# Expert routing that names its first eight experts from 64 sums, whole-row gathers throughout, and one place for the load of w_ple_gate

## The chip, the cores and the metric

The kernel runs as one program on all 8 cores of a Trainium2 chip. Every core handles 32 of the 256 tokens and reads all the weights it needs from the device's memory. The metric is the device time in microseconds of the slowest core. Engines are named as in the profile: PE is TensorE, DVE is VectorE, ACT is ScalarE, POOL is GpSimd, SP is SyncE. All data are float32.

## The reference

One decoder layer, D = 1024, with 256 tokens. The part that matters here comes after both attention branches and LN1, which give h:

```
q = (h @ peer_w_q).reshape(T, 8 heads, 2, 128)
s_half = einsum('thpd,hpnd->thpn', q, sub_keys)          # 2 x 128 scores a head
top_s, top_i = top_k(s_half, 16)
cand_s = top_s[:, :, 0, :, None] + top_s[:, :, 1, None, :]   # 16 x 16 sums
best_s, best_pos = top_k(cand_s, 16)
experts = (top_i[0] * 128 + top_i[1]) at best_pos ; gates = softmax(best_s)
a = h . u_tab[experts] ; out = sum(gates * gelu(a) * v_tab[experts])
r = alpha * h + out
x = LN2(r + sigmoid(r @ w_ple_gate + b) * (p @ w_ple_proj))
```

Each token has 8 heads x 16 experts, and each expert has a row of u and a row of v of 1024 numbers, looked up in tables of 16384 rows.

## The kernel before

Each core's 32 tokens stand on 128 partitions as four groups of 32: group c holds the heads 2c and 2c + 1 and the columns 256c to 256c + 255 of every row that is not split by heads. The two heads of a group are called e = 0 and e = 1. So a core does 32 gathers (`GATHERS`), the first 16 for e = 0 and the others for e = 1; each takes for each partition one row of the table `uv`, in which u and v of an expert stand side by side (8 KB a row, 1 MB a gather). Eight buffers `uv0` to `uv7` (`SLOTS`) lie over weights that are no longer needed then: the first four over `pwq0`, the others over `pwq1`.

Weights are loaded by SP, in a fixed order and each after a semaphore that says that its place is free (lines 299 to 327). The last of them are `pwq0` and `pwq1` (4 pieces each, the query weights of e = 0 and e = 1), and behind them, once the mix product has been computed (`mix_full`), the first three of the eight pieces of `w_ple_gate` (`PLE_EARLY = 3`, line 327). After that SP only writes the output. All these loads go through one hardware queue, in order.

GpSimd (lines 330 to 364) issues the gathers. Gather g = 0, 8 and 16 wait for the first, second and third signal `experts_ready`. The first four also wait for the first query product (`pq_full` 1), the next four for the second (`pq_full` 2), and from the ninth on each waits until the values of gather g - 8 have been multiplied (`values_done`), as it takes its buffer. The last gather (`LATE = 1`) is split: one gather of 128 half rows brings u, another v, by indices 2e and 2e + 1 that VectorE makes (`half_row`), each with a semaphore of its own. Behind the gathers GpSimd issues the other five pieces of `w_ple_gate` and the four of `w_ple_proj`.

TensorE computes the queries of e = 0 from `pwq0`, turns them, multiplies them by the sub keys (line 559, `sims_full` 1), then does the same for e = 1 from `pwq1` (`sims_full` 2). VectorE routes in the loop from line 869: for each e it finds the best 16 of 128 scores in both lists (`top16`: MAX8, MATCH_REPLACE8, FIND_INDEX8, again MAX8 and FIND_INDEX8), adds them to 256 sums (line 878), takes the best sums and names the experts (`name_experts`). For e = 0 this is done in two halves of eight, so that the first eight gathers can start after the first half. For e = 1 it is one piece.

Then, for each gather, VectorE takes the dot product of the u half with h (line 930), ScalarE the gelu, VectorE builds a diagonal matrix (line 920), and TensorE adds the v half into a bank (line 574). After the last of them come r (line 937), two transposes, the product with `w_ple_gate` (piece by piece as it arrives, line 384), the sigmoid, the product with `w_ple_proj` (line 590, four pieces), LN2 (lines 598 to 961) and the output.

The places that the change touches are the constants, the issue order of SP and GpSimd, one wait of TensorE and VectorE's routing.

Of the kernel before, what the change touches and what calls it, by code (L numbers as in the profile page):

```python
# [21 lines left out]
P = 128  # L22
D = 1024
# [25 lines left out]
LATE = 1  # L49
EXPERTS_FROM = (0, TK // 2, TK)  # L50
PLE_EARLY = 3
# [52 lines left out]
def memory(nc):  # L104
# [65 lines left out]
    r = put("cand2", [P, 2, TK * TK], r)  # L170
    r = put("best", [P, 2, TK], r)
# [6 lines left out]
    r = put("expert_last", [P, LATE], r)  # L178
    r = put("half_row", [P, 2, LATE], r, U32)
# [60 lines left out]
    "late_experts_ready out_written values_done dve_step").split()  # L240
# [18 lines left out]
def program(nc, io):  # L259
# [15 lines left out]
    with ExitStack() as ctx:  # L275
# [3 lines left out]
        v_in = [ctx.enter_context(nc.semaphore(f"late_v{i}_in")) for i in range(LATE)]  # L279
# [18 lines left out]
        def _(sp):  # L298
            def load(name, pieces=None):
                steps = m[name].shape[1] // PIECES[name]  # L300
                for i in range(PIECES[name]) if pieces is None else pieces:
                    k = slice(i * steps, (i + 1) * steps)
                    sp.dma_start(m[name][:, k], io[name][:, k]).then_inc(loaded[name][i], 16)
# [22 lines left out]
            sp.wait_ge(s["mix_full"], 1)  # L326
            load("w_ple_gate", range(PLE_EARLY))

# [5 lines left out]
        def _(pool):  # L334
# [8 lines left out]
            for g in range(GATHERS - LATE):  # L343
# [23 lines left out]
        def _(pe):  # L367
# [354 lines left out]
        def _(dve):  # L722
# [109 lines left out]
            def top16(pairs):  # L832
# [14 lines left out]


            def name_experts(e, lo, hi):

                n, these = hi - lo, slice(lo, hi)
                dv.done(nc.vector.tensor_scalar(m["bab"][:, e, 0, these], m["bpos"][:, e, these], 4, None, ALU.logical_shift_right))
                dv.done(nc.vector.tensor_scalar(m["bab"][:, e, 1, these], m["bpos"][:, e, these], TK - 1, None, ALU.bitwise_and))
# [3 lines left out]
                grid = [P, 2, n, TK]  # L857
                eq = m["eq"][:, e, 0:2 * n, :].rearrange("p (s k) a -> p s k a", s=2)
                dv.done(nc.vector.tensor_tensor(eq, m["babf"][:, e, :, these].unsqueeze(3).to_broadcast(grid),
                                                iota16.unsqueeze(1).unsqueeze(1).to_broadcast(grid), ALU.is_equal))  # L860
                dv.wait(dve)
                dv.done(nc.vector.tensor_tensor(eq, eq, m["topf"][:, 2 * e:2 * e + 2, :].unsqueeze(2).to_broadcast(grid), ALU.mult))
# [8 lines left out]
            for e in range(2):  # L871
                dve.wait_ge(s["sims_full"], e + 1)
                two = slice(2 * e, 2 * e + 2)
                top16([(ps[ROUTE_BANKS[e][2]][:, i * NK:(i + 1) * NK], m["sims2"][:, 2 * e + i, :], m["topv"][:, 2 * e + i, :],
                        m["topi"][:, 2 * e + i, :]) for i in range(2)])
                dv.done(nc.vector.tensor_copy(m["topf"][:, two, :], m["topi"][:, two, :]))
                grid = [P, TK, TK]
                dv.done(nc.vector.tensor_tensor(m["cand"][:, e, :].rearrange("p (a b) -> p a b", a=TK),
                                                m["topv"][:, 2 * e, :].unsqueeze(2).to_broadcast(grid),
# [181 lines left out]
```

## Time and profile before

| | us |
|---|---|
| three runs | 246.78, 247.78, 248.17 |
| median | 247.78 |
| the profiled execution | 247.58 |
| its span on the slowest core (core 5) | 245.5 |
| spans of all cores | 242.4 to 245.5 |

| engine, core 5 | busy us | share |
|---|---|---|
| PE | 155.5 | 63% |
| DVE | 89.7 | 37% |
| POOL | 46.1 | 19% |
| ACT | 41.5 | 17% |

The core moves 78.72 MB, 321 GB/s on the mean of the span. Busy is the time in which an instruction of the engine ran; DMA shares are those of the 16 DMA engines that serve one core. A row of a timeline gives start, duration, engine, line, operation, what it writes and reads, and in brackets how long the engine had been idle before it and what it was waiting for. GpSimd's rows for DMAs are the time of their issue, not of the transfer.

### The profile page before, as it was taken

Reading aid. Unit: us, or ns where it says so; the run is one execution under the profiler, and the core shown is the slowest. Engines: PE = TensorE matmul, PEld = TensorE weight load, DVE = VectorE, ACT = ScalarE, POOL = GpSimd, SP = SyncE. Lnnn points to the kernel's source line nnn. Section 1 sums busy time; section 2 is a strip of 40 time slices with the busy share of each in tenths; the row PEclk is TensorE's granted clock in tenths of the full one; section 3 lists DMA queues with packets and bytes.
Section 4 is the critical chain, followed back from the end, with each engine's and each line's share of the span. In section 5 each row is a group of like instructions: output and inputs, shape, how many; then the busy total and the mean of one; then the engine's idle time right before and its main releaser. Section 6 shows DMA issues by size and latency. Waiting matters only on the chain.

```text
span 245.5 us, 3054 instructions; the slowest of 8 cores (242.4 to 245.5 us)
## 1 busy us (share of the span) xinstructions
PE 155.5 (63%) x1253; PEld 71.4 (29%) x1253; DVE 89.7 (37%) x267; ACT 41.5 (17%) x111; POOL 46.1 (19%) x48
## 2 busy tenths in 40 slices
PE   0599999999999999759950053433333333333593
PEld 0373343854365465334520010100000000000152
DVE  3000300500000422130699874556555556453504
ACT  2006000330012354310140310000000000000313
POOL 0000000000000000000047053355335554900000
PEclk9996588888888888686875555555555555555568
DMA  6999999999989999999979999999999999999980
GB/s 178 251 352 331 332 336 353 364 339 331 359 312 348 328 330 352 335 344 342 325 226 327 312 330 343 342 340 354 347 346 336 331 347 354 331 332 295 352 306 29
DMA packets 10277, 78.72 MB, mean 321 GB/s; under 512 B 1172, under 2 KB 1300, under 8 KB 2836
## 3 DMA queue, kind: packets, MB, share of 16 engines
q1 hardware_dynamic: 4472, 41.30, 49.9%
q0 software_dynamic: 5792, 37.23, 45.2%
q8 instruction: 10, 0.16, 0.2%
q14 instruction: 3, 0.02, 0.0%
HBM read 78.39 MB, written 0.13 MB: 320 GB/s over the span
## 4 chain that ended last, share of the span: by engine, by line
PE 43%; DMA 39%; POOL 6%; DVE 6%; issue 4%; ACT 1%; POOLq 0%; DVEq 0%
DMA uv<-uv_dram,expert 25%; PE bank L374 15%; PE bank L384 12%; DMA w_ple_proj<-w_ple_proj_dram 11%; POOL uv L336 4%; PE bank L400 4%; DMA head<-head_dram 3%; PE bank L390 2%; PE bank L406 2%; PE bank L454 2%; PE bank L462 2%; PE bank L574 1%; POOL w_ple_gate L362 1%; POOL w_ple_proj L364 1%; PE bank L488 0%
## 5 line engine op out<-in xcount | busy, mean ns | idle before, releaser
L574 PE MATMUL bank<-uv,w_diag 128*32 128x256 f32 x256 | 34.4, 634 | 69.4 <-DVE w_diag L920 69.4
L336 POOL DMA_INDIRECT uv<-uv_dram,expert x31 | 38.7, 1249 | 165.9 <-DVE expert L866 124.3
L930 DVE SCALAR_TENSOR_TENSOR uv<-uv,h_rep 128x1024 f32<-128x1024 f32 x32 | 39.1, 1225 | 32.9 <-DMA uv<-uv_dram,expert 32.8
L574 PEld LDWEIGHTS bank<-uv,w_diag 128*32 128x32 f32 x256 | 6.6, 141 | 96.8 <-DVE w_diag L920 96.6
L704 ACT ACTIVATE act_gelu<-act 128x1 f32<-128x1 f32 x32 | 6.5, 203 | 83.6 <-DVE uv L930 83.6
L374 PE MATMUL bank<-w_k,head 128*128 128x512 f32 x32 | 19.1, 771 | 0.0
L374 PE MATMUL bank<-w_v,head 128*128 128x512 f32 x32 | 17.0, 699 | 0.0
L400 PE MATMUL bank<-head 128*128 128x288 f32 x32 | 9.8, 474 | 9.0 <-DMA head<-head_dram 9.0
L920 DVE TENSOR_SCALAR w_diag<-made,act_gelu,gates 128x32 f32<-128x32 f32 x32 | 13.1, 410 | 6.6 <-ACT act_gelu L704 6.5
L374 PEld LDWEIGHTS bank<-w_k,head 128*128 128x128 f32 x32 | 7.8, 246 | 11.9 <-issue 11.9
L384 PE MATMUL bank<-pwq,hT 128*32 128x256 f32 x128 | 10.3, 487 | 0.3 <-DMA pwq<-pwq_dram 0.3
L400 PEld LDWEIGHTS bank<-head 128*128 128x128 f32 x32 | 7.1, 225 | 11.2 <-DMA head<-head_dram 9.0
L374 PEld LDWEIGHTS bank<-w_v,head 128*128 128x128 f32 x32 | 7.0, 222 | 9.1 <-issue 9.1
L781 DVE RECIPROCAL small<-small 128x1 f32<-128x1 f32 x1 | 0.2, 164 | 24.4 <-ACT small L657 24.4
L384 PE MATMUL bank<-w_gate,head 128*32 128x256 f32 x128 | 9.1, 437 | 0.0
L759 DVE TENSOR_SCALAR mask<-bank,head 128x256 f32<-128x256 f32 x1 | 0.5, 484 | 21.3 <-ACT rows L608 21.3
L250 DVE TENSOR_TENSOR rope_tmp<-k,head 128x64 f32<-128x64 f32 x4 | 0.7, 222 | 16.6 <-ACT k L608 16.6
L384 PEld LDWEIGHTS bank<-pwq,hT 128*32 128x32 f32 x128 | 4.8, 135 | 5.5 <-issue 2.1
L384 PE MATMUL bank<-w_ple_gate,rT 128*32 128x256 f32 x64 | 5.8, 543 | 0.4 <-ACT rT L608 0.4
L384 PE MATMUL bank<-w_out,mergedT 128*32 128x256 f32 x64 | 5.7, 536 | 0.5 <-ACT mergedT L608 0.5
L384 PEld LDWEIGHTS bank<-w_gate,head 128*32 128x32 f32 x128 | 4.7, 123 | 4.2 <-issue 1.2
L406 PE MATMUL bank<-rows 4*128 4x512 f32 x8 | 5.1, 784 | 0.0
(221 smaller groups left out, 165.9 us busy)
## 6 DMA issues: line engine op xcount, KB each, us to landing
w_gate<-w_gate_dram SPq DMA_DIRECT2D x2, 4096.0 KB, 35.7
pwq<-pwq_dram SPq DMA_DIRECT2D x8, 1024.0 KB, 17.0
w_out<-w_out_dram SPq DMA_DIRECT2D x4, 1024.0 KB, 19.5
w_br<-w_br_dram SPq DMA_DIRECT2D x2, 2048.0 KB, 19.1
w_ple_gate<-w_ple_gate_dram POOLq DMA_DIRECT2D x5, 512.0 KB, 22.9
w_k<-w_k_dram SPq DMA_DIRECT2D x2, 1024.0 KB, 14.9
w_q<-w_q_dram SPq DMA_DIRECT2D x1, 2048.0 KB, 22.1
w_cq<-w_cq_dram SPq DMA_DIRECT2D x1, 2048.0 KB, 26.9
```

What stands on the lines that cost most here:

```text
L336: pool.indirect_dma_start(out=dst, out_offset=None, in_=table, in_offset=bass.IndirectOffsetOnAxis(ap=index, axis=0)).then_inc(arrived, 16)
L374: last = nc.tensor.matmul(ps[bank + n][:, 0:cols], m["xT"][:, k, n * P:(n + 1) * P], m[name][:, k, :], start=(k == 0), stop=(k == KD - 1))
L384: last = nc.tensor.matmul(tile(bank, c, at, at + cols), stationary(k), m[name][:, begin + k, c * cols:(c + 1) * cols], start=(first and k ...
L390: return nc.tensor.transpose(ps[bank][0:width, at:at + P], x, ident)
L400: last = nc.tensor.matmul(ps[n][:, 0:CKR], m["xT"][:, k, n * P:(n + 1) * P], m["w_ckv"][:, k, :], start=(k == 0), stop=(k == KD - 1))
L406: nc.tensor.matmul(ps[4 + i][:, :], m["rows4"][:, R_SEL:R_SEL + P], m["rows4"][:, i * 512:(i + 1) * 512], start=True, stop=True).then_inc( ...
L454: last = nc.tensor.matmul(ps[c // 2][:, c % 2 * T:(c % 2 + 1) * T], m["w_kv_up"][:, k, c * P:(c + 1) * P], m["ckvT"][:, k, :], start=(k == ...
L462: last = nc.tensor.matmul(ps[2 + n][:, 0:W], m["ckvT"][:, k, n * P:(n + 1) * P], m["w_kv_up"][:, k, W:2 * W], start=(k == 0), stop=(k == K ...
L574: last = nc.tensor.matmul(tile(7, c, 0, DQ), m["w_diag"][:, g % WE, :], m[f"uv{g % SLOTS}"][:, D + c * DQ:D + (c + 1) * DQ], start=(g == 0 ...
L704: nc.scalar.activation(m["act_gelu"][:, g:g + 1], m["act"][:, g:g + 1], ACT.Gelu).then_inc(s["gelu_ready"], 1)
L920: nc.vector.tensor_scalar(m["w_diag"][:, g % WE, :], tok, m["act_gelu"][:, g:g + 1], m["gates"][:, g:g + 1], ALU.mult, ALU.mult).then_inc( ...
L930: nc.vector.scalar_tensor_tensor(out=u, in0=u, scalar=1.0, in1=m["h_rep"][:], op0=ALU.mult, op1=ALU.mult, accum_out=m["act"][:, g:g + 1]). ...
```

## The change

For e = 0 the routing first takes the top eight of each list, adds them to 8 x 8 = 64 sums (`few`), takes the eight best of these with their indices and names these experts, with masks of 8 in place of 16 (`name_experts(..., side=8)`). After that it finds places 9 to 16 of both lists, makes the 256 sums, removes the eight best from them by value, and finds and names the second eight. For e = 1 the same steps as before run in nearly the same order. The function `top16` becomes `top8` and `next8`.

The last gather takes whole rows as all others do, on the third signal of `experts_ready`, so `half_row`, `expert_last`, two semaphores and TensorE's wait on one of them go. SP no longer loads pieces of `w_ple_gate`; GpSimd issues all eight behind the last gather, after a wait for `mix_full`.

```diff
-            sp.wait_ge(s["mix_full"], 1)
-            load("w_ple_gate", range(PLE_EARLY))
...
-            for g in range(GATHERS - LATE):
+            for g in range(GATHERS):
                 if g in EXPERTS_FROM:
                     pool.wait_ge(s["experts_ready"], EXPERTS_FROM.index(g) + 1)
...
-            halves = io["uv"].rearrange("e (w d) -> (e w) d", w=2)
-            pool.wait_ge(s["late_experts_ready"], 1)
-            for w in range(2):
-                for i in range(LATE):
-                    g = GATHERS - LATE + i
-                    pool.wait_ge(s["values_done"], g - SLOTS + 1)
-                    gather(m[f"uv{g % SLOTS}"][:, w * D:(w + 1) * D], halves, m["half_row"][:, w, i:i + 1],
-                           (uv_in[g % SLOTS], v_in[i])[w])
-
-            for k in range(PLE_EARLY, KD):
+            pool.wait_ge(s["mix_full"], 1)
+            for k in range(KD):
                 pool.dma_start(m["w_ple_gate"][:, k], io["w_ple_gate"][:, k]).then_inc(loaded["w_ple_gate"][k], 16)
...
-                if g >= GATHERS - LATE:
-                    pe.wait_ge(v_in[g - GATHERS + LATE], 16)
...
-            def top16(pairs):
+            def top8(pairs):
                 for src, _, vals, _ in pairs:
                     dv.done(nc.vector.max(vals[:, 0:8], src))
                 dv.wait(dve)
-                for src, rest, vals, idx in pairs:
+                for src, _, vals, idx in pairs:
+                    dv.done(nc.vector.max_index(idx[:, 0:8], vals[:, 0:8], src))
+
+            def next8(pairs):
+                for src, rest, vals, _ in pairs:
                     dv.done(nc.vector.match_replace(rest, vals[:, 0:8], src, LOWEST))
-                    dv.done(nc.vector.max_index(idx[:, 0:8], vals[:, 0:8], src))
                 dv.wait(dve)
                 for _, rest, vals, _ in pairs:
                     dv.done(nc.vector.max(vals[:, 8:16], rest))
...
+            def sums_of(e, out, side):
+                grid = [P, side, side]
+                dv.done(nc.vector.tensor_tensor(out.rearrange("p (a b) -> p a b", a=side),
+                                                m["topv"][:, 2 * e, 0:side].unsqueeze(2).to_broadcast(grid),
+                                                m["topv"][:, 2 * e + 1, 0:side].unsqueeze(1).to_broadcast(grid), ALU.add))
...
-            def name_experts(e, lo, hi):
+            def name_experts(e, lo, hi, side=TK):
...
+                top8(lists)
+                if e == 0:
+                    few = m["few"][:]
+                    sums_of(e, few, 8)
+                    dv.wait(dve)
+                    dv.done(nc.vector.tensor_copy(m["topf"][:, two, 0:8], m["topi"][:, two, 0:8]))
+                    top8([(few, None, best, bpos)])
+                    dv.wait(dve)
+                    name_experts(e, 0, TK // 2, 8)
+                next8(lists)
                 dv.done(nc.vector.tensor_copy(m["topf"][:, two, :], m["topi"][:, two, :]))
+                sums_of(e, cand, TK)
+                dv.wait(dve)
                 if e == 0:
+                    next8(products)
+                    name_experts(e, TK // 2, TK)
                 else:
-                    top16([(cand, cand2, best, bpos)])
+                    top8(products)
+                    next8(products)
                     name_experts(e, 0, TK)
-
-            last = slice(TK - LATE, TK)
...
-            nc.vector.tensor_scalar(m["half_row"][:, 1, :], m["expert_last"][:], 2.0, 1.0, ALU.mult,
-                                    ALU.add).then_inc(s["late_experts_ready"], 1)
```

## Rows read from the trace of the kernel before

**Rows 1.** Span and mean granted TensorE clock of three cores.
```profile
core 0: 244.1 us, clock 0.730
...
core 4: 242.7 us, clock 0.676
core 5: 245.5 us, clock 0.672
```

**Rows 2.** The page, the span in 40 slices: GB/s, core 5.
```profile
GB/s 178 251 352 331 332 336 353 364 339 331 359 312 348 328 330 352 335 344 342 325 226 327 312 330 343 342 340 354 347 346 336 331 347 354 331 332 295 352 306 29
```

**Rows 3.** The chain that ended last, core 5: start, us, what.
```profile
214.28 25.94 DMA w_ple_proj<-w_ple_proj_dram
...
240.26 0.47 PE bank L590 x8
...
241.44 0.40 PE bank L598 x2
```

**Rows 4.** Windows, core 5: PE, PEld, DVE, ACT, POOL; the last three are PEclk, DMA share, GB/s.
```profile
124.00:126.00 2.00, 1.18 (x14) 0.34 (x6) 1.86 (x7) 0.66 (x2) 0.57 (x1) 0.81 0.79 281
126.00:128.00 2.00, 1.26 (x24) 0.69 (x24) 1.79 (x9) 1.88 (x3) 1.53 (x2) 0.81 0.67 127
128.00:130.00 2.00, 0.00 (x0) 0.00 (x0) 1.93 (x12) 0.00 (x0) 1.66 (x2) 0.50 0.83 266
132.00:220.00 88.00, 30.04 (x224) 5.83 (x224) 52.35 (x107) 7.65 (x33) 40.33 (x37) 0.50 1.00 339
```

**Rows 5.** The same windows of core 0 (the first) and of core 4 (the second).
```profile
124.00:126.00 2.00, 1.72 (x16) 0.39 (x8) 0.30 (x2) 0.21 (x1) 1.70 (x2) 0.50 1.04 363
...
128.00:130.00 2.00, 0.00 (x0) 0.00 (x0) 1.93 (x13) 0.00 (x0) 1.70 (x2) 0.50 1.04 440
```

**Rows 6.** Timeline of VectorE in the routing, core 5 (the last row of e = 1).
```profile
118.66 0.50 DVE L835 MAX8 topv<-bank 128x8 f32<-128x128 f32 x2 [9.01 <-PE bank L559]
...
120.99 0.28 DVE L845 FIND_INDEX8 topi<-topv,sims 128x8 uint32<-128x128 f32 x1
...
122.11 0.43 DVE L886 MAX8 best<-cand 128x8 f32<-128x256 f32 x1
...
123.60 0.43 DVE L859 TENSOR_TENSOR eq<-babf,made 128x256 f32<-128x256 f32 x1
...
124.97 0.17 DVE L866 SCALAR_TENSOR_TENSOR expert<-key 128x8 uint32<-128x8 f32 x1
...
134.86 0.69 DVE L859 TENSOR_TENSOR eq<-babf,made 128x512 f32<-128x512 f32 x1
```

**Rows 7.** Timeline of GpSimd, core 5: the first gather's issue.
```profile
125.43 1.14 POOL L336 DMA_INDIRECT uv<-uv_dram,expert  x1 [124.27 <-DVE expert L866]
```

**Rows 8.** Timelines: GpSimd and VectorE (core 0), VectorE (core 7), TensorE (cores 0, 5).
```profile
121.12 1.14 POOL L336 DMA_INDIRECT uv<-uv_dram,expert  x1 [119.96 <-DVE expert L866]
...
143.51 1.35 POOL L336 DMA_INDIRECT uv<-uv_dram,expert  x1 [12.53 <-PE bank L574]
...
128.53 0.50 DVE L835 MAX8 topv<-bank 128x8 f32<-128x128 f32 x2 [4.20 <-PE bank L559]
...
131.84 0.50 DVE L835 MAX8 topv<-bank 128x8 f32<-128x128 f32 x2 [8.54 <-remote]
...
123.78 1.94 PE L384 MATMUL bank<-pwq,hT 128*32 128x256 f32 x16 [1.95 <-DMA pwq<-pwq_dram]
...
123.43 1.26 PE L384 MATMUL bank<-pwq,hT 128*32 128x256 f32 x16 [0.28 <-DMA pwq<-pwq_dram]
```

**Rows 9.** SP's three w_ple_gate loads on core 5 and their time to landing.
```profile
L303 SPq DMA_DIRECT2D w_ple_gate<-w_ple_gate_dram x3: 328/502/623, 106.3 to 107.2; - x3
...
DMA to landing us min/median/max: 18.4/19.0/19.6
```

**Rows 10.** Windows at the end: core 5 (the first) and core 0 (the second).
```profile
236.00:238.00 2.00, 2.00 (x31) 1.10 (x25) 0.00 (x0) 0.00 (x0) 0.00 (x0) 0.69 1.04 424
...
236.00:238.00 2.00, 1.79 (x36) 0.57 (x28) 0.00 (x0) 0.88 (x2) 0.00 (x0) 1.00 0.20 82
```

More of the change, by code:

```diff
@@ L170, in memory @@
     r = put("cand2", [P, 2, TK * TK], r)
+    r = put("few", [P, 64], r)
     r = put("best", [P, 2, TK], r)
@@ L298, in _, with load @@
         def _(sp):
-            def load(name, pieces=None):
+            def load(name):
                 steps = m[name].shape[1] // PIECES[name]
-                for i in range(PIECES[name]) if pieces is None else pieces:
+                for i in range(PIECES[name]):
                     k = slice(i * steps, (i + 1) * steps)
@@ L856, in name_experts @@
                 dv.wait(dve)
[L857 to L858 removed]
+                grid = [P, 2, n, side]
+                eq = m["eq"][:, e, 0:2 * n, 0:side].rearrange("p (s k) a -> p s k a", s=2)
                 dv.done(nc.vector.tensor_tensor(eq, m["babf"][:, e, :, these].unsqueeze(3).to_broadcast(grid),
[L860 removed]
+                                                iota16[:, 0:side].unsqueeze(1).unsqueeze(1).to_broadcast(grid), ALU.is_equal))
                 dv.wait(dve)
[L862 removed]
+                dv.done(nc.vector.tensor_tensor(eq, eq, m["topf"][:, 2 * e:2 * e + 2, 0:side].unsqueeze(2).to_broadcast(grid), ALU.mult))
                 dv.wait(dve)
@@ L873, in _ @@
                 two = slice(2 * e, 2 * e + 2)
-                top16([(ps[ROUTE_BANKS[e][2]][:, i * NK:(i + 1) * NK], m["sims2"][:, 2 * e + i, :], m["topv"][:, 2 * e + i, :],
-                        m["topi"][:, 2 * e + i, :]) for i in range(2)])
+                lists = [(ps[ROUTE_BANKS[e][2]][:, i * NK:(i + 1) * NK], m["sims2"][:, 2 * e + i, :], m["topv"][:, 2 * e + i, :],
+                          m["topi"][:, 2 * e + i, :]) for i in range(2)]
+                cand, cand2, best, bpos = m["cand"][:, e, :], m["cand2"][:, e, :], m["best"][:, e, :], m["bpos"][:, e, :]
@@ L876, in _ @@
+                products = [(cand, cand2, best, bpos)]
+                top8(lists)
[8 more added lines that the diff above has]
+                next8(lists)
                 dv.done(nc.vector.tensor_copy(m["topf"][:, two, :], m["topi"][:, two, :]))
-                grid = [P, TK, TK]
@@ L878, in _ @@
-                dv.done(nc.vector.tensor_tensor(m["cand"][:, e, :].rearrange("p (a b) -> p a b", a=TK),
-                                                m["topv"][:, 2 * e, :].unsqueeze(2).to_broadcast(grid),
-                                                m["topv"][:, 2 * e + 1, :].unsqueeze(1).to_broadcast(grid), ALU.add))
+                sums_of(e, cand, TK)
                 dv.wait(dve)
-                cand, cand2, best, bpos = m["cand"][:, e, :], m["cand2"][:, e, :], m["best"][:, e, :], m["bpos"][:, e, :]
@@ L883, in _ @@
                 if e == 0:
-                    for lo in (0, TK // 2):
-                        these = slice(lo, lo + TK // 2)
-                        dv.done(nc.vector.max(best[:, these], cand2 if lo else cand))
-                        dv.wait(dve)
-                        dv.done(nc.vector.max_index(bpos[:, these], best[:, these], cand2 if lo else cand))
-                        dv.wait(dve)
-                        name_experts(e, lo, lo + TK // 2)
-                        if lo == 0:
-                            dv.done(nc.vector.match_replace(cand2, best[:, these], cand, LOWEST))
-                            dv.wait(dve)
-                else:
-                    top16([(cand, cand2, best, bpos)])
+                    next8(products)
@@ L896, in _ @@
+                    name_experts(e, TK // 2, TK)
+                else:
+                    top8(products)
+                    next8(products)
                     name_experts(e, 0, TK)
-            last = slice(TK - LATE, TK)
-            dv.done(nc.vector.scalar_tensor_tensor(out=m["expert_last"][:], in0=m["key"][:, 1, 0, last], scalar=float(NK),
-                                                   in1=m["key"][:, 1, 1, last], op0=ALU.mult, op1=ALU.add))
-            dv.wait(dve)
-            dv.done(nc.vector.tensor_scalar(m["half_row"][:, 0, :], m["expert_last"][:], 2.0, None, ALU.mult))
```

12 lines of the change are left out of this document (4 added, 8 removed).

## The prediction, made before the changed kernel was run

> **What bounds the kernel now.** I read the views in this order: the cores, the slices of the page, the windows of single stretches, the chain of waits, then the timelines of VectorE, GpSimd and TensorE around the routing.
>
> Core 5 is the slowest, 245.5 us of span; core 0 takes 244.1 and core 4, its neighbour, 242.7 [rows 1]. The profiled execution took 247.58 us, so 2.1 us lie around the span; the median of the three runs shown is 247.78, so I add what I find on the trace to 247.78. Over the whole span the GB/s line hardly leaves 310 to 360 [rows 2]: every weight and every gathered row passes once, and the load stream is the clock of the kernel. The end of the chain says the same: the last 25.94 us before the last matmul group are the landing of w_ple_proj, behind everything issued before it, and 5.3 us of arithmetic and output follow (240.2 to 245.5) [rows 3]. So a change counts by what it does to the stream: bytes, order, or time in which the 16 DMA engines have nothing to do. Both kernels move the same bytes.
>
> On core 5 the stream has one hole. In the gather stage it runs at 339 GB/s; in 124 to 126, 126 to 128 and 128 to 130 us it has 281, 127 and 266 [rows 4]. What is missing is 2 x (58 + 212 + 73) = 686 KB, or 2.0 us at 339. The SP queue has run out and the first gathers' rows don't flow yet. Core 0 has no such hole: 363 GB/s in 124 to 126 [rows 5]. The reason is the routing: on core 5 it starts at 118.66 us and the first gather is issued at 125.43 [rows 6, 7], 1.14 us of issue and some 2 us before its rows flow in force (266 GB/s after 128); on core 0 that gather was issued at 121.12 [rows 8], while SP's loads were still moving.
>
> **Part 1, the first eight experts.** Now VectorE goes from 118.66 to 124.97 + 0.17 = 125.14 before the index is there, 6.5 us [rows 6]. The new order, from rows of the same kind: two MAX8 over 128 (0.50) and two index searches over 128 with their value loads (0.62) as now, to 119.8. The 64 sums: an elementwise operation takes 0.43 over 256 elements and 0.69 over 512 [rows 6], so about 1 ns an element and 0.17 fixed; 64 cost 0.24 and 128 cost 0.30. Cast of indices 0.1 of its own; MAX8 over 64: 0.25 over 128 and 0.43 over 256 give 0.19; search over 64, 0.28 over 128 [rows 6], about 0.2 and 0.09 of value load. Then the naming: shift, mask and cast 0.45, compare, multiply and reduce over 128 elements 3 x 0.31 instead of 3 x 0.45, the index 0.17. Sum 0.5 + 0.6 + 0.2 + 0.1 + 0.2 + 0.3 + 0.45 + 0.93 + 0.17 and some 0.15 of step waits = 3.6 us. The first index stands at 122.25 instead of 125.14: **2.9 us earlier**. GpSimd's other wait for that gather, the first pwq product, is over by then: the first MAX8 reads what was made from it.
>
> The work put off (replace, second MAX8 and search of both lists, 256 sums, replace, MAX8, search, naming of the second eight at full width) costs 5.8 us behind it, so the first head's routing takes 9.4 us instead of 9.9, and three short operations go at its end (0.3 us). That is hidden on both kinds of core: on core 0 VectorE waits 4.20 us for the second similarity product anyway, and on core 5, where it comes 0.7 us sooner than now, the ninth gather is issued around 143 us as on core 0, while the first eight, 24.7 us of stream from 128.5 on, still move for ten microseconds [rows 7, 8]. Nobody waits for the second eight indices sooner than four or more gather issues later.
>
> **Part 2, w_ple_gate.** Three loads of 512 KB leave SP's queue and go to GpSimd's, behind the last gather. SP has only the output's wait after them, so nothing is queued behind; on GpSimd the new wait on the mix product was met some 100 us before. The three issues cost GpSimd 1.6 us more at its very end, with 20 us of transfers outstanding: nothing. But the three loads were what kept the engines busy between pwq and the gathers. They are 1.57 MB, 4.6 us at 339 GB/s. They now come in the tail, where they lengthen the stream by exactly what they no longer fill. So the hole grows by 4.6 - 2.9 = **1.7 us**, on the mean over the engines.
>
> The end waits for the last engine, not for the mean. TensorE waits for the last piece of pwq1 until 123.43 us on core 5 [rows 8]; the last w_ple_gate piece was issued at 107.2 and landed 19.6 us later at most, 126.8 [rows 9]. For the engine that lags, the removed loads thus filled only 3.4 us, and its idle time grows by 3.4 - 2.9 = 0.5. Ends of the range for this term: 0.5 and 1.7; I take 1.1, as a hole aligns the engines and then the mean counts as much as the last. Of it, a fifth comes back: once core 4 has ended, core 5 moves 424 GB/s [rows 10], so 1.1 us of stream at 339 costs 0.9.
>
> That such a hole is used by the neighbour is in the rows: core 4 moved 440 GB/s in 128 to 130 us [rows 5], when core 5 moved little (the two spans start at moments that need not agree to the microsecond). The Trainium skill, page HBM Reference, states that the two cores of a domain share its bandwidth, a core alone measuring about 425 GB/s and each of two about 358; the trace agrees, with 424 and 339. If that sharing returned the whole hole, this term would be 0.
>
> **Part 3, whole rows for the last gather.** One gather of 128 rows instead of two of 128 half rows: the same bytes, one issue of 1 us less on GpSimd, hidden. Its dot product starts a half row later, but now 5 MB instead of 3.5 MB lie behind it, so 4.6 us of slack are won there: r, its transposes and most of the gate product end before the stream does. The gate product is spread out by its arrivals. TensorE's clock rose from 0.50 to 1.00 late in the present, unbroken product (0.69 in 236 to 238 [rows 10]); in the gather stage, busy 30 of 88 us, it stays at 0.50 [rows 4]. If it stays there, the two TensorE steps on the end chain, 0.47 and 0.40 us [rows 3], grow. Bounds 0 and 0.9 (both doubled); I take 0.2, since much of them is latency.
>
> **Sum.** +0.9 + 0.2 = +1.1 us on the late core: 247.58 becomes 248.7, and on the median 247.78 + 1.1 = **248.9 us**.
>
> **The rivals.**
> A. The forecast: the late-routing core decides. Its own range is 0.5 to 1.9 us more, 248.3 to 249.7.
>
> B. The lagging engine bridges the hole. On core 0 TensorE waited for the last piece of pwq1 until 123.78 [rows 8], and the gathers would flow from about 121.3 (issue 121.12 less 2.9, plus the 3.1 from issue to flow that core 5 shows, 125.43 to 128.5). There the last engine has no idle time; only the others have, and they catch up with nobody. If no core is as late as core 5, the time changes by the clock alone: +0.2, 248.0 us. For it: a core's routing needs only be as early as core 0's. Against: the time is that of the slowest, and core 5 is it by 1.2 us.
>
> C. A second hole, slower still. Eight gathers are 8.4 MB, 24.7 us of stream; started at 121.3 on core 0 they last to 146.0. The ninth waits for the first slot: issued at 143.51 [rows 8], its rows flow about 3 us later, 146.6. And gathers that start before pwq1 has landed take turns with it on the lagging engine: what is left of it there at 121.3, 2.5 us, takes up to 5. Then the second similarities come up to 2.5 us later, and with them gates, dot products and the ninth gather: rows at 149, 3 us of hole. Core 7 shows how this looks: its second routing starts at 131.84 instead of 128.53 [rows 8]. The price is the full 1.7 us plus about 0.8 us, +2.5: 250.3 us. It decides once the ninth gather's rows come later than 24.7 us after the first's. The Trainium skill, page DMA: Bandwidth & Descriptors, section Queues, rings and completion order, states that an engine goes round between the queues that have work, packet by packet. By it the first gathers would take half of the lagging engine from pwq1; no row here shows the packets, and the late second routing of core 7 is at best a hint.
>
> D. Faster, by alignment. At the end of core 0 the stream is down to 82 GB/s in 236 to 238 us, while one or a few engines finish [rows 10]; its last landing, taken 5.3 us before the span's end as on core 5, is at 238.8 [rows 1, 3]. On core 5, whose hole let all engines start the gathers together, 424 GB/s hold until 238. Spread evenly, the 0.2 MB that core 0 still moves after 236 would be done by 236.6, 2.2 us sooner. If holes now align the engines on every core, each gains up to 2.2 and pays its hole; with 0.9 us of hole the time falls by 1.3, to 246.5 us. It decides where the spread saved exceeds the hole. Against: core 5 is aligned already and still the slowest.
>
> **How the numbers follow.** Chances: A 0.45, B 0.2, C 0.25, D 0.1. What a measurement of this kernel can tell from no change is about 0.5%, 1.24 us, so the borders are 246.5 and 249.0. A lies on the upper border, somewhat under half of it above (0.2); with C, and a hundredth or two of B, slower has 0.46. D gives 0.07 of faster. The rest, 0.47, is within. The range: from 247.2 (B with 0.6 us of D's gain, most of D left out) to 250.4 (C's value); outside lie most of D and the upper half of C, some 0.2.
>
> **What the new profile would show.** Step 1: the first gather issued 3.9 us after the first MAX8 of the routing, instead of 6.8. Step 2: windows between the end of pwq and the first gather rows with less traffic than now, 3 to 4 us of it missing on a late core, over 1 on the others. Step 3: last gather landed 15 us before the stream's end, TensorE waiting for pieces of w_ple_gate. C would show as low GB/s some 25 us after the first gather; D as a full stream up to the last landing; B as holes with an unchanged end. I am wrong if the routing gains less than 2.9 us (each microsecond is one of hole), or if no core has its routing late.

## The result, and the profile after

| | before | after |
|---|---|---|
| median of 32 runs each | 247.41 us | 249.83 us |
| lowest to highest | 246.09 to 249.65 | 246.92 to 252.23 |
| ratio to before, 95% interval | | 1.0070 (1.0048 to 1.0092) |
| the profiled execution | 247.58 us | 250.41 us |

The changed kernel is slower by 0.7%, 1.7 us (0.007 x 247.41), inside the range, with the sign that the sum had; the sum said +1.1. The ratio leaves out executions in which the cores of one die were disturbed, which the medians do not, so it is smaller than the ratio of the medians; the profile below is from such an execution (cores 4 to 7), and I check each reading on it against a second profile of the same program (e9, below).

Spans and mean granted clock of four cores after the change, to set beside [rows 1]:

```profile
core 0: 242.2 us, clock 0.729
...
core 4: 248.0 us, clock 0.666
core 5: 246.4 us, clock 0.666
...
core 7: 247.9 us, clock 0.669
```

Late are now cores 4 and 7, no longer core 5. Core 0 has become shorter than it was (242.2 against 244.1 us), core 4 longer by 5.3.

The page, GB/s in 40 slices, of core 7 (the other late core), beside [rows 2], which is core 5 before:

```profile
GB/s 181 270 321 338 345 342 359 344 336 349 333 321 353 340 341 337 345 337 348 178 301 305 330 358 250 330 341 332 333 346 348 344 334 349 345 334 340 347 290 24
```

The dip in the slices from 117 to 130 us was 325, 226 and now is 178, 301, and a second one (250) has come at 149 to 155.

Step 1 first. Timeline of VectorE on core 4 (as in [rows 6]) and, last, of GpSimd (as in [rows 7]):

```profile
117.79 0.50 DVE L819 MAX8 topv<-bank 128x8 f32<-128x128 f32 x2 [9.56 <-PE bank L545]
...
118.88 0.20 DVE L839 TENSOR_TENSOR few<-topv 128x64 f32<-128x64 f32 x1
...
119.20 0.22 DVE L819 MAX8 best<-few 128x8 f32<-128x64 f32 x1
...
121.25 0.17 DVE L862 SCALAR_TENSOR_TENSOR expert<-key 128x8 uint32<-128x8 f32 x1
...
121.70 1.14 POOL L330 DMA_INDIRECT uv<-uv_dram,expert  x1 [120.53 <-DVE expert L862]
```

From the first MAX8 to the first gather's issue it is 121.70 - 117.79 = 3.91 us, where core 5 took 6.77 before; 3.9 was predicted. Core 5 (115.17, 119.07) and e9's core 7 (114.45, 118.36) have the same 3.9. The small operations came out as priced: 0.20 for the 64 sums where 0.24 was taken, 0.22 for MAX8 over them where 0.19 was.

Step 2, the hole. Windows of core 4, then of core 0 (the last column is GB/s; as in [rows 4, 5]):

```profile
118.00:120.00 2.00, 2.00 (x22) 1.05 (x23) 1.86 (x13) 0.00 (x0) 0.00 (x0) 0.81 0.89 307
120.00:122.00 2.00, 2.00 (x36) 1.01 (x28) 1.79 (x11) 0.00 (x0) 0.30 (x1) 0.81 0.21 86
122.00:124.00 2.00, 1.55 (x24) 0.45 (x16) 1.90 (x10) 0.00 (x0) 1.70 (x2) 0.81 0.04 12
124.00:126.00 2.00, 0.51 (x6) 0.24 (x6) 1.83 (x8) 0.85 (x3) 1.39 (x3) 0.81 0.50 106
126.00:128.00 2.00, 1.32 (x24) 0.66 (x24) 1.15 (x4) 1.69 (x2) 1.54 (x2) 0.65 0.94 365
...
122.00:124.00 2.00, 1.65 (x16) 0.39 (x8) 0.20 (x2) 0.29 (x1) 0.05 (x1) 0.50 1.03 430
```

At 339 GB/s core 4 misses 2 x (32 + 253 + 327 + 233) = 1.69 MB in four windows, 5.0 us. Predicted were 3.7 on a late core (2.0 + 1.7). Core 0, whose first MAX8 is at 112.77, has no hole at all and moves 430 GB/s; predicted was a hole of over 1 us there too.

What a hole costs the core that has it can be read from this one execution, by putting each core's missing stream beside its span. The rows are the mean of 40 us, from 116 to 156, for core 1 and core 5 (last column GB/s):

```profile
116.00:156.00 40.00, 17.82 (x166) 5.51 (x164) 31.05 (x104) 6.34 (x18) 16.93 (x16) 0.59 0.97 322
116.00:156.00 40.00, 16.84 (x164) 5.23 (x162) 29.57 (x103) 6.34 (x18) 16.18 (x16) 0.57 0.91 301
```

Missing is 40 x (339 - GB/s) / 339. For all eight cores:

| core | first MAX8 | GB/s, 116 to 156 | missing, us | span, us |
|---|---|---|---|---|
| 6 | 113.40 | 351 | -1.4 | 241.9 |
| 0 | 112.77 | 336 | 0.4 | 242.2 |
| 3 | 113.82 | 333 | 0.7 | 243.5 |
| 1 | 115.35 | 322 | 2.0 | 244.8 |
| 2 | 115.99 | 316 | 2.7 | 245.1 |
| 5 | 115.17 | 301 | 4.5 | 246.4 |
| 4 | 117.79 | 294 | 5.3 | 248.0 |
| 7 | 117.64 | 291 | 5.7 | 247.9 |

A straight line through the eight cores gives 0.9 us of span for each microsecond of missing stream, and the small holes lie on it with the large ones. The later a core's routing starts, the more is missing; only core 5 doesn't fit that, and it has a second hole (see e8). The same reading of the profiles of e2, e6, e10 and e9 below gives 0.9, 1.2, 0.9 and 1.2 us of span for a microsecond missing.

Step 3. Timeline of TensorE at the end of core 4: start, duration, and in brackets what it had waited for:

```profile
236.43 0.64 PE L370 MATMUL bank<-w_ple_gate,rT 128*32 128x256 f32 x8 [0.32 <-DMA w_ple_gate<-w_ple_gate_dram]
238.82 0.64 PE L370 MATMUL bank<-w_ple_gate,rT 128*32 128x256 f32 x8 [1.75 <-DMA w_ple_gate<-w_ple_gate_dram]
240.07 1.08 PE L370 MATMUL bank<-w_ple_gate,rT 128*32 128x256 f32 x8 [0.61 <-DMA w_ple_gate<-w_ple_gate_dram]
240.92 2.28 PE L574 MATMUL bank<-w_ple_proj,head 128*32 128x128 f32 x32
```

TensorE now waits for three pieces of w_ple_gate in turn, as predicted. In the present order before the change the 64 products ran unbroken for 5.82 us, and the clock had risen. Now it falls to half between the pieces. The same 8 products take 0.64 us at full clock and 1.08 at half, and the 32 with w_ple_proj come behind them at half clock. How much the end grows by it can be read by putting the end of the stream side by side. One-microsecond windows of core 4 after, PEclk and GB/s in the columns third from last and last:

```profile
239.00:240.00 1.00, 0.46 (x8) 0.00 (x0) 0.00 (x0) 0.00 (x0) 0.00 (x0) 0.80 0.91 369
240.00:241.00 1.00, 0.93 (x12) 0.42 (x16) 0.00 (x0) 0.00 (x0) 0.00 (x0) 0.50 0.64 258
```

and of core 5 before:

```profile
237.00:238.00 1.00, 1.00 (x20) 0.64 (x16) 0.00 (x0) 0.00 (x0) 0.00 (x0) 0.88 1.06 430
238.00:239.00 1.00, 0.87 (x22) 0.40 (x14) 0.00 (x0) 0.30 (x1) 0.00 (x0) 1.00 0.63 250
239.00:240.00 1.00, 0.79 (x16) 0.30 (x16) 0.39 (x2) 0.98 (x2) 0.00 (x0) 1.00 0.19 74
```

The stream falls off alike: 258 GB/s in the microsecond from 240 after, 250 in that from 238 before. From there to the span's end it is 248.0 - 240 = 8.0 us after and 245.5 - 238 = 7.5 before. So the slow clock and the late order of the products cost up to 0.5 us. Another way to read it is from the last landing of w_ple_proj. After the change, for the last two of its four issues on core 4:

```profile
L350 POOL DMA_DIRECT2D w_ple_proj<-w_ple_proj_dram x2: 596/597/598, 212.6 to 213.2; - x2
...
DMA to landing us min/median/max: 29.3/29.3/29.4
```

The last landing is at 213.2 + 29.3, that is 242.5, 5.5 us before the end; before it was at 240.2, 5.3 us before the end. That gives 0.2, and on e9's core 7, where the landing is at 208.2 + 30.1 = 238.3 and the end at 244.1, 0.5. The tail costs **0.2 to 0.5 us**, where 0.2 was taken inside bounds of 0 and 0.9.

### The profile page after: what moved, and what is told of

Its sections match the earlier page's. It is cut to its first block, busy times and chain, and to the rows that moved or that the text cites. A ratio compares the mean times of both kernels' runs of the same rounds, so it can differ in the third digit from the quotient of the medians.

```text
span 247.9 us, 3050 instructions; the slowest of 8 cores (241.9 to 248.0 us)
## 1 busy us (share of the span) xinstructions
PE 157.5 (64%) x1253; PEld 71.1 (29%) x1253; DVE 89.2 (36%) x266; ACT 41.5 (17%) x111; POOL 49.5 (20%) x50
## 4 chain that ended last, share of the span: by engine, by line
PE 44%; DMA 31%; DVE 11%; POOL 5%; issue 3%; another core or an unknown queue 2%; ACT 1%; DVEq 0%; POOLq 0%
DMA uv<-uv_dram,expert 17%; PE bank L360 15%; PE bank L370 13%; DMA w_ple_gate<-w_ple_gate_dram 11%; PE bank L386 4%; POOL uv L330 4%; DMA head<-head_dram 3%; PE bank L376 2%; PE bank L392 2%; PE bank L440 2%; PE bank L448 2%; POOL w_ple_gate L348 1%; PE bank L558 1%; DVE uv L921 1%
## 5 line engine op out<-in xcount | busy, mean ns | idle before, releaser
L330 POOL DMA_INDIRECT uv<-uv_dram,expert x32 | 42.5, 1330 | 164.3 <-DVE expert L862 120.4
L911 DVE TENSOR_SCALAR w_diag<-made,act_gelu,gates 128x32 f32<-128x32 f32 x32 | 13.6, 425 | 6.6 <-ACT act_gelu L688 6.5
L370 PE MATMUL bank<-w_ple_gate,rT 128*32 128x256 f32 x64 | 6.8, 557 | 2.2 <-DMA w_ple_gate<-w_ple_gate_dram 1.7
L819 DVE MAX8 topv<-bank 128x8 f32<-128x128 f32 x4 | 1.0, 291 | 15.2 <-PE bank L545 9.0
```

The costliest lines, as they stand in the source:

```text
L330: pool.indirect_dma_start(out=dst, out_offset=None, in_=table, in_offset=bass.IndirectOffsetOnAxis(ap=index, axis=0)).then_inc(arrived, 16)
L370: last = nc.tensor.matmul(tile(bank, c, at, at + cols), stationary(k), m[name][:, begin + k, c * cols:(c + 1) * cols], start=(first and k ...
L911: nc.vector.tensor_scalar(m["w_diag"][:, g % WE, :], tok, m["act_gelu"][:, g:g + 1], m["gates"][:, g:g + 1], ALU.mult, ALU.mult).then_inc( ...
```

## The experiments

All ratios are to the kernel before, run on the same chip beside them, with 95% intervals. The kernels came in three groups, and the kernel before had medians of 247.18 (e1 to e4), 247.14 (e5 to e8) and 245.72 us (e9 to e12).

| kernel | routing (1) | early pieces (2) | last gather (3) | ratio |
|---|---|---|---|---|
| e5 | new | 3 | halves | 1.0005 (0.9994 to 1.0016) |
| e2 | old | 0 | halves | 1.0225 (1.0186 to 1.0264) |
| e3 | old | 3 | whole | 1.0048 (1.0029 to 1.0066) |
| e1 | new | 3 | whole | 1.0051 (1.0035 to 1.0067) |
| e6 | new | 0 | halves | 1.0122 (1.0105 to 1.0139) |
| e10, the same as e6 | new | 0 | halves | 1.0113 (1.0074 to 1.0152) |
| after | new | 0 | whole | 1.0070 (1.0048 to 1.0092) |
| e9, the same as after | new | 0 | whole | 1.0047 (1.0028 to 1.0067) |
| e11 | new | 1 | whole | 1.0003 (0.9988 to 1.0018) |
| e7 | new | 2 | whole | 1.0003 (0.9989 to 1.0017) |
| e4 | new | 8 | whole | 1.0345 (1.0313 to 1.0378) |
| e8 | new, e = 1 put off | 0 | whole | 1.0079 (1.0062 to 1.0096) |
| e12 | new, e = 1 put off | 2 | whole | 1.0025 (1.0008 to 1.0043) |

**Part 2 alone (e2).** The kernel before with this edit:

```diff
-PLE_EARLY = 3
+PLE_EARLY = 0
...
-            sp.wait_ge(s["mix_full"], 1)
-            load("w_ple_gate", range(PLE_EARLY))
...
-            for k in range(PLE_EARLY, KD):
+            pool.wait_ge(s["mix_full"], 1)
+            for k in range(KD):
```

> The kernel before with part 2 alone: GpSimd loads all eight pieces of w_ple_gate behind the gathers, the routing is the old one. Lost fill: a hole of 4.6 us (1.57 MB at 339 GB/s) on every core, on top of the 2.0 us of a late core; with the part that overlapping ends and the neighbour give back, 2.5 to 4.5 us slower than the kernel before (ratio 1.010 to 1.018). Rival, that the lagging DMA engine bridges the hole and sets the end: within 1 us of the kernel before.

It takes 252.45 us, +2.25% or 5.6 us, more than the 2.5 to 4.5 expected. Windows of core 7, the slowest:

```profile
118.00:120.00 2.00, 0.27 (x8) 0.18 (x12) 1.83 (x9) 0.00 (x0) 0.00 (x0) 1.00 0.88 291
120.00:122.00 2.00, 0.81 (x16) 0.24 (x8) 1.86 (x7) 0.00 (x0) 0.24 (x1) 0.71 0.37 135
122.00:124.00 2.00, 1.78 (x16) 0.59 (x16) 1.83 (x8) 0.00 (x0) 1.74 (x2) 0.50 0.00 0
124.00:126.00 2.00, 1.02 (x10) 0.47 (x10) 0.87 (x3) 1.00 (x3) 1.46 (x3) 0.50 0.58 184
```

For two microseconds not a byte moves. What is missing is 2 x (48 + 204 + 339 + 155) = 1.49 MB, 4.4 us. After 128 the stream stays thin, so that over 116 to 156 us core 7 misses 5.9 us, more than the 4.6 us of the three pieces. Its neighbour, core 6, misses 2.8 and has a span of 245.8 against 248.8. Over the eight cores the mean is 4.2 us. So of the 4.6 us that the pieces filled about 0.4 come back on the mean, nothing on the slowest core, and with the tail on top the 5.6 us are covered.

**Part 1 alone (e5).** The kernel before with the new routing, three early pieces and half rows kept.

```diff
+                top8(lists)
+                if e == 0:
+                    few = m["few"][:]
+                    sums_of(e, few, 8)
...
+                    name_experts(e, 0, TK // 2, 8)
+                next8(lists)
```

> Part 1 alone: the new routing, with three pieces of w_ple_gate behind pwq1 and half rows for the last gather as in the kernel before. Theory now: with three early pieces the end is a near tie between the stream and the chain behind the last gather (e3_only_whole_row and e1_fill_back were over that tie by 1.2 us, the dot product having to wait for whole rows). With half rows the tie is back where it was, and the hole of late cores is filled: 0 to 1 us below the kernel before (ratio 0.996 to 1.000). Rival, that the routing itself costs something (two queues taking turns delay pwq1's last piece): as slow as e1_fill_back, 1.005.

Nothing is gained: 1.0005. Windows of core 7, its slowest, in the gap:

```profile
120.00:122.00 2.00, 0.33 (x8) 0.24 (x12) 1.90 (x12) 0.00 (x0) 1.14 (x1) 1.00 0.90 272
122.00:124.00 2.00, 0.74 (x16) 0.17 (x8) 1.86 (x8) 0.00 (x0) 1.68 (x2) 0.72 0.96 346
```

There is no hole to speak of between SP's loads and the gathers (272 and 346 GB/s, 385 in the next window). But there is hardly one with the old routing either, as long as three pieces are early. In the profile of the kernel before, core 5 alone has a hole; the other seven cores move 328 to 363 GB/s over 116 to 132 us. And e3, which has the old routing and the three pieces too, has none on any of its eight cores: 329 to 339 GB/s over the same 16 us. The row of its core 1, the lowest of them, where the routing starts last (116.32):

```profile
116.00:132.00 16.00, 9.36 (x102) 4.32 (x94) 11.59 (x54) 2.54 (x4) 7.04 (x8) 0.71 0.99 329
```

So part 1 closes a hole that, with three early pieces, the profiles show on a single core of a single execution; core 5's routing at 118.66 was the latest start in any of them. That accounts for part 1 being worth nothing while the early pieces stand. e5 doesn't show that a small hole is free.

**Part 3 alone (e3), and parts 1 and 3 (e1).** e3 is the kernel before with the last gather whole:

```diff
-LATE = 1
...
-            for g in range(GATHERS - LATE):
+            for g in range(GATHERS):
```

> The kernel before with part 3 alone: the last gather takes whole rows, nothing else changes. I expect no difference (ratio 0.999 to 1.001), as the stream carries the same bytes and its end is set by w_ple_proj. The rival that two gathers of half rows slow the stream in 222 to 228 us (297 GB/s on core 5) gives 0.5 us less.

e1 is the changed kernel with the three early pieces given back to SP:

```diff
+            sp.wait_ge(s["mix_full"], 1)
+            load("w_ple_gate", range(PLE_EARLY))
...
-            pool.wait_ge(s["mix_full"], 1)
-            for k in range(KD):
+            for k in range(PLE_EARLY, KD):
```

> The changed kernel with its part 2 undone: SP again loads three pieces of w_ple_gate behind pwq1. Theory of the lost fill: the engines have work until the first gathers' rows flow, which is 2.9 us earlier than in the kernel before, so the 2.0 us hole of a late core goes too: some 1 to 1.5 us below the kernel before (ratio 0.994 to 0.997), 3 us below the changed one, and no window under 300 GB/s between pwq and the gathers. Rival, that the new routing or the whole-row gather is what costs: it stays 1 to 2 us above the kernel before.

Both are slower by half a per cent, 1.2 us, where no difference (e3) and a gain (e1) had been expected. The chain that ended last in e3:

```profile
206.65 22.39 DMA uv<-uv_dram,expert
...
233.67 5.86 PE bank L371 x64
239.55 0.39 ACT ple L695
```

No landing of a weight stands in it any more: the last gather, its products, r, and then 64 products with w_ple_gate in one go (5.86 us), with every piece there already. With five pieces behind the last gather and a whole row in it, the arithmetic behind the gather ends after the stream; the half row had kept it just ahead. In the chain of e1 the same 64 products run unbroken for 5.51 us. So whole rows need more than five pieces behind the last gather. In the full change they have eight.

**Parts 1 and 2 without part 3 (e6, again as e10).** The changed kernel with the half rows put back (the lines that the diff of part 3 removes).

> The changed kernel with half rows for its last gather, so parts 1 and 2 without 3. With eight pieces behind the last gather its chain has slack, so the whole rows should cost nothing there: same as the changed kernel, 1.006 to 1.009 of the kernel before. Rival, that whole rows cost 0.5% wherever they stand (as in e3_only_whole_row): 1.002.

1.0122, and in the third group:

> The program of e6_halves_moved beside the changed kernel on one chip. Theory: with eight pieces behind the last gather it doesn't matter whether that gather takes whole or half rows: equal to e9_after_again within 0.3%. Rival: half rows cost stream time there (its 1.0122 was above the changed kernel's 1.007): 0.3 to 0.5% above e9_after_again.

1.0113. In the four windows from 118 to 126 us e10's slowest core, 5, moves 320, 90, 0 and 274 GB/s. At 339 GB/s 2 x (19 + 249 + 339 + 65) = 1.34 MB are missing, 4.0 us. Both were expected to equal the changed kernel, and are slower than it. Against e5, the two kernels say what the move costs once the routing is faster: 1.17% and 1.08%, **2.7 to 2.9 us**. Against e2 they say what the faster routing is worth once the pieces are moved: 1.03% and 1.12%, **2.5 to 2.8 us** (2.9 had been predicted).

**The changed kernel again (e9).** No edit, in one group with e10.

> The changed kernel itself, on the same chip as the next three and against the same runs of the kernel before: the measure for them. I expect 1.005 to 1.011 of the kernel before, its first ratio having been 1.007 on several chips.

1.0047. Windows of core 7, its slowest, in the hole and, from the fifth row, at the end:

```profile
118.00:120.00 2.00, 0.36 (x8) 0.00 (x0) 1.90 (x13) 0.00 (x0) 1.37 (x2) 1.00 0.92 324
120.00:122.00 2.00, 1.07 (x16) 0.42 (x16) 1.86 (x9) 0.00 (x0) 1.67 (x2) 1.00 0.69 209
122.00:124.00 2.00, 0.88 (x11) 0.42 (x15) 1.81 (x7) 0.00 (x0) 0.93 (x1) 0.63 0.97 283
124.00:126.00 2.00, 1.50 (x14) 0.47 (x6) 0.00 (x0) 0.38 (x1) 0.64 (x1) 0.50 0.95 291
...
235.00:236.00 1.00, 0.18 (x4) 0.18 (x8) 0.00 (x0) 0.00 (x0) 0.00 (x0) 0.59 0.96 389
236.00:237.00 1.00, 1.00 (x16) 0.36 (x11) 0.00 (x0) 0.03 (x1) 0.00 (x0) 0.50 0.65 262
237.00:238.00 1.00, 1.00 (x24) 0.40 (x16) 0.08 (x1) 0.98 (x2) 0.00 (x0) 0.50 0.17 70
```

The hole misses 2 x (15 + 130 + 56 + 48) = 0.50 MB, 1.5 us, far less than on core 4 above: no core of this execution had a clock under 0.714, and none its first MAX8 after 114.45. Its mean over the eight cores, from 116 to 156 us, is 1.0 us missing, against 2.5 in the first profile. The tail falls off in the same way: 262 GB/s in the microsecond from 236, and 244.1 - 236 = 8.1 us from there to the end. Against e10, whole rows save 0.66% (1.6 us), with intervals that do not meet; the first profile's kernel against e6 gives 0.5% (1.3 us). So in the times part 3, which does harm with three early pieces, helps once they are gone. The profiles don't show it doing so. e10's cores miss 2.3 us on the mean over 116 to 156, e9's 1.0, and their spans differ by about as much (244.3 and 243.0 on the mean), so the difference is there before the last gather is issued; e10's core 3 and e9's core 1, with 0.2 and 0.9 us missing, both have a span of 242.0. In e10 two cores began their routing late (117.17 and 117.50), in e9 none, and both kernels have the same instructions up to there.

**How many early pieces (e4, e11, e7).** The changed kernel as in e1, with another number:

```diff
+PLE_EARLY = 2
...
+            load("w_ple_gate", range(PLE_EARLY))
```

All eight:

> The changed kernel, but SP loads all eight pieces of w_ple_gate behind pwq1. If only holes counted, this would be as fast as with three pieces back (1 to 1.5 us below the kernel before) or faster. But then only 1 MB (3.1 us) follows the last gather, while from the start of its dot product to the start of the gate product 4.6 us and to its end 10.4 us pass: the end goes over to TensorE and VectorE, and I expect 3 to 5 us more than the kernel before (ratio 1.012 to 1.02).

1.0345, 8.5 us more, where 3 to 5 had been expected. Lines of its chain:

```profile
215.31 22.04 DMA uv<-uv_dram,expert
...
239.23 1.13 PE bank L560 x8
...
241.98 5.58 PE bank L372 x64
```

The last gather's landing at 237.4, then everything behind it in a row. This is the other end of the balance, and the row that shows the arithmetic behind the last gather uncovered. Two pieces:

> The changed kernel with two pieces of w_ple_gate on SP behind pwq1, whole rows as changed. One piece is 1.55 us of stream at 339 GB/s. The chain behind the last gather gets 1.5 us more slack than in e1_fill_back, so it leaves the end again; the hole is one piece less than 2.9 us wide on a late core: none on most. Theory of the tie: 1.2 to 1.7 us below e1_fill_back, ratio 0.997 to 1.001. If the order of the last loads did not matter, it would equal e1_fill_back.

1.0003. Its slowest core, 6, has no hole (330, 301 and 346 GB/s in the windows from 118 to 124 us), and the end of its chain is again a landing of w_ple_proj, the last in the stream, with a product at full clock (0.47 us):

```profile
212.07 26.98 DMA w_ple_proj<-w_ple_proj_dram
239.09 0.47 PE bank L576 x8
```

One piece:

> The changed kernel with one piece of w_ple_gate on SP behind pwq1. Lost fill against e7_two_early: one piece, 1.55 us of stream. The first gathers' rows flow from some 121 to 123 us, the SP queue ends about 1.5 us before: a hole of 1 to 1.5 us on the mean over the engines, half of the one of the changed kernel. Ratio to the kernel before 1.002 to 1.005, between e7_two_early (1.000) and the changed kernel. If the hole were bridged by the lagging engine, 1.000.

1.0003 too, where 1.002 to 1.005 had been expected. A single piece of 512 KB, 1.5 us of stream, is enough: its cores miss 0.7 us on the mean over 116 to 156, against 1.0 in e9 on the same chip and 4.5 to 5.7 on the late cores of the first profile. With one piece or two early, the arithmetic behind the last gather is covered as well. The ladder 0, 1, 2, 3, 8 is 1.0047 to 1.0070, 1.0003, 1.0003, 1.0051, 1.0345.

**The second hole (e8, e12).** In the profile of the changed kernel core 5 has a hole 27 us after its first gather. Windows of core 5, then the same two of its neighbour, core 4:

```profile
146.00:148.00 2.00, 1.46 (x16) 0.37 (x16) 2.00 (x7) 0.41 (x2) 1.73 (x2) 0.50 0.30 61
148.00:150.00 2.00, 1.73 (x16) 0.23 (x12) 2.00 (x4) 0.20 (x1) 1.46 (x3) 0.50 0.77 225
...
146.00:148.00 2.00, 1.73 (x16) 0.26 (x13) 2.00 (x4) 0.20 (x1) 1.43 (x2) 0.50 1.00 410
148.00:150.00 2.00, 1.37 (x12) 0.20 (x8) 1.62 (x4) 0.20 (x1) 1.65 (x2) 0.50 0.99 418
```

It misses 2.3 us of stream (2 x (278 + 114) KB at 339), and core 4 takes up 410 and 418 GB/s meanwhile. The Trainium skill, page HBM Reference, section Specifications (TRN2), has two cores sharing a domain's bandwidth, with about 425 GB/s for one that streams alone; the trace agrees, with 410 and 418 while core 5 moved 61 and 225. Core 5's second routing had begun only at 131.01 us and core 7's at 133.35. In that profile core 5 misses only 1.0 us over 116 to 132, less than core 1 (2.1), and yet its span is 246.4 against 244.8: the second hole is in its span. e2 has such a pair too. Its cores 1 and 5 both move 283 GB/s over 116 to 132; core 5 has a second hole, and its span is 248.6 against 245.7. Their 40 us, core 1 first:

```profile
116.00:156.00 40.00, 16.48 (x162) 5.04 (x154) 29.75 (x97) 6.34 (x18) 17.84 (x16) 0.58 0.93 312
116.00:156.00 40.00, 15.12 (x138) 4.46 (x138) 28.13 (x94) 6.14 (x17) 14.71 (x15) 0.57 0.91 293
```

e8 multiplies the first four rows of e = 0 before it routes e = 1, so that buffers come free sooner:

```diff
+            route(0)
+            gates_of(0)
+            dve.wait_ge(s["hrep_ready"], 2)
+            for g in range(GATHERS):
+                if g == FIRST:
+                    diagonal(g - 1)
+                    route(1)
+                    gates_of(1)
```

> The changed kernel, with VectorE taking the gates and the first four dot products of e = 0 before it routes e = 1, so that the ninth gather is issued some 8 us sooner. Theory of the second hole: cores 4, 5 and 7 of the changed kernel's profile had one or nearly had one at 146 to 152 us; it goes on all cores, while the first hole stays: 0.3 to 1 us below the changed kernel, ratio to the kernel before 1.003 to 1.006, and no window under 300 GB/s between 130 and 200 us. Rival, that the second hole costs nothing because the cores that have it do not set the end or catch up from their neighbour: 1.007 as the changed kernel.

On core 5 of e8 the windows from 144 to 150 us have 381, 311 and 365 GB/s. The hole is gone, and the time is 1.0079, no better than 1.0070 and 1.0047; 1.003 to 1.006 had been expected. With two early pieces as well:

> Both cures together: two pieces of w_ple_gate on SP, and the first four dot products of e = 0 ahead of the routing of e = 1. No hole at all is left in the stream after 20 us. The theory that only holes count gives what e7_two_early still had: on its cores nearly none, so 0 to 0.5 us below it, ratio 0.997 to 1.000. If VectorE's and ScalarE's new order costs something of its own, above 1.001.

1.0025, against 1.0003 for e7 and for e11, where there was no second hole to cure. By its expectation that speaks for a cost of the new order itself, of some 0.2%, though the intervals overlap. And e9 has no second hole on any core (329 to 341 GB/s over 144 to 156 us), so e8 may have removed one that many executions lack. So the second hole is real and is paid by the core that has it, but it isn't what makes the changed kernel slower as a rule: e9, without it, takes 1.0047.

## Why the prediction was right in sign, and where its terms were off

**Part 1** held to the hundredth of a microsecond in the trace (3.91 for 3.9), and in worth: 2.5 to 2.8 us for 2.9, as long as part 2 is in. That VectorE's postponed work is hidden also held: e5 has all of it and is not slower.

**Part 2, the discount on the hole, failed.** The prediction had a hole growing by 1.7 us on the mean, took 1.1 of it because the engine that lags fills a part, and 0.9 because the neighbour gives back bandwidth. The 1.7 itself came out in the first pair of profiles: over 116 to 156 us the eight cores miss 0.8 us on the mean before and 2.5 after. The discounts did not. On the core that has a hole each microsecond of it costs 0.9 to 1.2 us of span, the slowest core's hole is deeper than the mean (5.3 and 5.7 us against 2.5; in e2 5.9 against 4.2), and what the neighbour takes up meanwhile does not reach the slowest core before the end (in e2 core 6 ends 3.0 us ahead of core 7). Measured in time, the move costs 2.7 to 2.9 us with the new routing and half rows (e6 and e10 against e5), tail included, where 1.1 was forecast for hole and tail.

The prediction also took core 5's late routing (118.66) and its hole of 2.0 us for the kernel's own. e3's profile shows eight cores without one, with the same three early pieces and the old routing. What the move then costs goes by how late a core starts its routing, and this differs from execution to execution: with the same program the slowest core misses 5.3 us in one (core 4) and 1.7 in the other (e9's core 7).

**Part 3** was undersized in one term and missed another. The clock term was taken as 0.2 and is 0.2 to 0.5, within its bounds: the mechanism (waits between pieces keep TensorE at half clock) is in the rows, while the price counted two steps of the chain and left out that the 32 products with w_ple_proj now stand in a row behind the last piece of w_ple_gate, 2.28 us at half clock. And whole rows were priced at 0, but the times are 1.3 to 1.6 us shorter with them (e6 and e10 against after and e9). That the whole row needs the slack which more pieces behind it give is shown by e3 and e1 against e7; why it should be faster than half rows then is not explained. In e10 the gate's products wait for landings, so it is the stream that is late there and not the arithmetic. In the two profiles the difference lies in the holes before the last gather; whether it does in the other executions, or half rows of 4 KB in 144 more packets slow the stream too, stays open.

**The sum.** 2.7 to 2.9 for the hole and the tail, less 1.3 to 1.6, gives the measured 1.2 (e9) to 1.7; as both terms are differences to e6 and e10, this closes by construction and proves neither. The forecast's 1.1 came from a hole priced over a microsecond too low and from leaving out a saving: two errors that nearly cancelled. That it came so near is luck.

**The rivals.** A, the late core decides, is what the spans show: the two cores with the latest routing (first MAX8 at 117.79 on core 4 and 117.64 on core 7) are the longest, 248.0 and 247.9 us. But e9 is slower than the kernel before with no routing as late as that, so the late core makes the loss larger and is not needed for it. B describes core 0, shorter than before and without a hole; its end, a time that does not change, is what e11 gives with one early piece, but that the lagging engine does the bridging is not shown. C's second hole came where it was placed, 27 us after the first gather on cores 5 and 7, and it is in their spans; its mechanism is not in the rows. C had the second similarities late because pwq1 and the first gathers take turns; core 5's last pwq1 product starts at 120.78 us, earlier than before (123.43), and its similarities end at 126.5, yet VectorE starts on them only at 131.01. D was not seen: the span grows with the missing stream and never falls. The stream does not end in one way with a hole and in another without: e5's core 7, without one, falls off in 172, 107, 98 and 57 GB/s, e7's core 6, also without one, in 246, 66 and 37, and e9's core 7, with one, in 262, 70 and 16.

## What to carry to other kernels

When loads are moved out of a gap that they fill, price the gap at its full width on the slowest core: here every microsecond without traffic cost the core that had it about one, whether the hole was small, large or a second one. Look at the gap on every core, and in more than one execution if there is one: the late core that the forecast was built on was the exception. Before the move, count what must lie behind the last gather to cover the arithmetic after it: here zero or three pieces in front cost 0.5 to 0.7% and one or two cost nothing, because two limits meet. And look at what a product that now waits piece by piece does to TensorE's clock for everything in line behind it.

## What was not expected of the hardware

- A hole is paid nearly in full, though the neighbour moves over 400 GB/s in it: in e2, 4.2 of the 4.6 us stay missing on the mean of the eight cores, and core 6 ends 3.0 us before core 7.
- The signal of the second similarity product reached VectorE at 131.01 us on core 5 and at 133.35 on core 7, in rows that name no instruction as the releaser ("remote"), 4.5 and 6.0 us after the product's modelled end. The kernel before had it on cores 6 and 7 [rows 8], and e2 on cores 4, 5 and 6; e9 had it on none. Its cause was not tried.
- The same program has a hole of 5.0 us in one execution (core 4, mean clock 0.666, first MAX8 at 117.79) and of 1.5 us in another (e9's core 7, 0.716, 114.45). How late the routing is goes with the granted clock, though not closely: core 6 after, at 0.672, had its first MAX8 at 113.40.
